# Moving one gate's conditioning product of a two-model chain from a TensorE chunk stream into a feed-forward loop on VectorE

## The diff under test

The two chunks of `ada_w_2[0]` that hold `g2` are no longer loaded in front, and their 128 small matmuls, the copy of their rows and the row broadcast ahead of the first feed-forward go. Instead the same 1024 columns are passed transposed as eight blocks of 128 x 1024 (`adaG`, 512 KB each). Each of the steps 1 to 8 of the first feed-forward takes one block: SyncE loads it to a single buffer behind the step's other loads, after the product that used the block before it, and VectorE multiplies it by the condition's row and sums, ahead of `hidden(g, 1, i)`. The gate is made from the resulting columns ahead of step 10. The first feed-forward's load loop is three rounds and two steps outside it, in place of four rounds; the semaphores of the high parts become one.

```diff
@@ -280,6 +280,8 @@
         halves = (modrow[:, 512:2560], ctx_in.rearrange("p t d -> p (t d)"))
+        single = modrow[:, 3584:4608]
+        acc2 = modcol[:, 2, :]
         crow = modrow[:, 2560:3584]
@@ -395,7 +397,7 @@
-            for c in range(12):
+            for c in range(10):
                 load(RL0 + c, A["ada_w_2"][c], CHUNK)
@@ -455,8 +457,8 @@
                 if d:
-                    before = 2 * (d - 1) + h + 1
-                    sp.wait_ge(ad_used, before if i is None else i * 4 + before)
+                    before = h + (1 if d == 1 else 29 if d == NF else 3 * d - 3)
+                    sp.wait_ge(ad_used, before if i is None else i * 6 + before)
                 else:
@@ -483,6 +485,13 @@
                     ada_load(c if l == 0 else NF, 0, i)
+                if l == 0 and 1 <= c <= 2:
+                    if c == 2:
+                        sp.wait_ge(ad_used, 5)
+                    sp.dma_start(single, A["adaG"][c - 1]).then_inc(ad1_in, 16)
+                elif l == 0 and i is not None:
+                    sp.wait_ge(ad_used, i * 6 + 3 * c - 1)
+                    sp.dma_start(single, A["adaG"][bass.ds(i * 2 + c - 1, 1)].rearrange("d p n -> p (d n)")).then_inc(ad1_in, 16)
@@ -490,9 +499,12 @@
                     sp.dma_start(CB("pool"), A["conb"][:, CONB["pool"][0]:CONB["pool"][1]]).then_inc(pool_in, 16)
-                with sp.Fori(0, (NF - 3) // 2) as i:
+                rounds = (NF - 3) // 2 - (l == 0)
+                with sp.Fori(0, rounds) as i:
                     for c in (3, 4):
                         ffn_step(l, c, i)
+                for c in range(2 * rounds + 3, NF):
+                    ffn_step(l, c)
             for n, (t, a) in enumerate(((0, 0), (0, 512), (1, 0), (1, 512))):
@@ -646,7 +658,6 @@
             nc.scalar.activation(modrow[:, 0:256], modrow[:, 2048:2304], ACT.Copy)
-            nc.scalar.activation(modrow[:, 256:512], modrow[:, 2816:3072], ACT.Copy)
@@ -808,18 +819,15 @@
                 ffn_step(l, 0)
-                rounds = (NF - 1) // 2 - l
-                with act.Fori(0, rounds) as i:
+                with act.Fori(0, (NF - 3) // 2) as i:
                     for c in (1, 2):
                         ffn_step(l, c, i)
-                for c in range(2 * rounds + 1, NF):
-                    ffn_step(l, c, None, c < NF - 1)
-                    if c == NF - 2:
-                        gate(6, 0)
+                ffn_step(l, NF - 2)
+                gate(4 + 2 * l, 2 - 2 * l)
+                ffn_step(l, NF - 1, None, l == 0)
...
             norm(3, after(3))
-            gate(4, 2)
             norm_out(3, 4)
@@ -1077,9 +1085,10 @@
-                done(dve, RL0 + NS * n + NS - 1)
-                m = modrow[:, 1536 + n * 768:1536 + (n + 1) * 768]
-                tt(m, ps[:, 0:2, :].rearrange("p b n -> p (b n)")[:, 0:768], m, ALU.add).then_inc(ada_ev, 1)
+                done(dve, RL0 + (5, 9)[n])
+                w = (768, 512)[n]
+                m = modrow[:, 1536 + n * 768:1536 + n * 768 + w]
+                tt(m, ps[:, 0:2, :].rearrange("p b n -> p (b n)")[:, 0:w], m, ALU.add).then_inc(ada_ev, 1)
@@ -1430,14 +1439,14 @@
                     if g:
-                        dve.wait_ge(w13_high, 4 * (g - 1) + n + 1 if i is None else i * 8 + (4 * (g - 1) + n + 1))
+                        dve.wait_ge(w_high, 6 * (g - 1) + n + 1 if i is None else i * 12 + (6 * (g - 1) + n + 1))
                     last = low(piece(w13L[s], n), piece(w13[s], n), piece(w13H[s], n))
...
                 if g:
-                    dve.wait_ge(w2_high, 2 * g if i is None else i * 4 + 2 * g)
+                    dve.wait_ge(w_high, 6 * g if i is None else i * 12 + 6 * g)
                 low(w2L[g % 2], w2[g % 2], w2H[g % 2]).then_inc(w2_split, 1)
@@ -1496,6 +1505,9 @@
                     ada_blocks(d, i, (3,), into)
+                if l == 0 and i is not None:
+                    dve.wait_ge(ad1_in, i * 32 + 16 * c)
+                    stt(single, single, 1.0, crow, ALU.mult, ALU.mult, accum_out=acc2[:, 7 + c:8 + c]).then_inc(ad_used, 1)
                 hidden(g, 1, i)
@@ -1506,21 +1518,24 @@
                 with dve.Fori(0, rounds) as i:
-                    link.enter(i, 9 - l)
+                    link.enter(i, 10 - 2 * l)
                     for c in (1, 2):
...
                     if l == 0:
-                        dve.wait_ge(ad_used, i * 4 + 6)
+                        dve.wait_ge(ad_used, i * 6 + 8)
                         link(nc.vector.tensor_copy(acc[:, bass.ds(i * 8 + 4, 8)], acc[:, 48:56]))
+                        link(nc.vector.tensor_copy(acc2[:, bass.ds(i * 2, 2)], acc2[:, 8:10]))
                 link.leave(rounds)
                 ffn_step(l, NF - 2)
+                if l == 0:
+                    tt(acc2[:, 0:8], acc2[:, 0:8], CB("ada1")[:, 48:56], ALU.add).then_inc(ad_cols, 1)
                 ada_biases(40 * l, 40 + 8 * l)
...
             ffn(0)
-            dve.wait_ge(ad_cols, 1)
+            dve.wait_ge(ad_cols, 2)
             modulation(acc[:, 0:16], V("nmix1"))
@@ -1585,11 +1600,11 @@
-            def gate_columns(n, c0, b0):
+            def gate_columns(n, cols, b0):
...
                 for k in range(KD):
-                    last = mm(ps[:, b0 + k // 4, (k % 4) * P:(k % 4 + 1) * P], acc[:, c0 + k:c0 + k + 1].to_broadcast([P, P]),
+                    last = mm(ps[:, b0 + k // 4, (k % 4) * P:(k % 4 + 1) * P], cols[:, k:k + 1].to_broadcast([P, P]),
                               ident, start=True, stop=True)
@@ -1785,7 +1800,7 @@
             queries(0)
-            for u, (a, b, c) in enumerate((((2,), (), (3,)), ((4,), (5,), (6,)), ((7,), (8,), (9,)), ((10,), (11,), ()))):
+            for u, (a, b, c) in enumerate((((2,), (), (3,)), ((4,), (5,), (6,)), ((7,), (8,), ()), ((9,), (), ()))):
                 scores(u)
@@ -2166,17 +2181,17 @@
                 if l:
-                    gate_columns(2, 40, 0)
+                    gate_columns(3, acc[:, 40:48], 0)
+                else:
+                    gate_columns(1, acc2[:, 0:8], 2)
                 ffn_step(l, NF - 1)
...
             pe.wait_ge(g_ev, 3)
-            gate_row(1, 10, 2)
             busy(0, 3)
...
             busy(0, 7)
-            pe.wait_ge(g_ev, 4)
             ffn(0)
-            gate_columns(1, 16, 2)
+            gate_columns(2, acc[:, 16:24], 2)
             busy(0, 6)
@@ -2303,6 +2318,7 @@
         "w_ada": by_column(a["w_ada"][0], 512), "ada_w_2": by_column(a["ada_w_2"][0], 512),
+        "adaG": a["ada_w_2"][0, :, 5 * D:].T.reshape(8, P, D),
         "adaT": a["ada_w_2"][1].T.reshape(12, 2, 2, P, D).swapaxes(2, 3).reshape(12, 2, P, 2 * D),
```

More of the change, by code:

```diff
@@ L69 @@
 for _n, _w in [("cosn", 512), ("sinn", 512), ("cosd", 128), ("nsind", 128), ("pool", 2048), ("rcos", 64),
-               ("rsin", 64), ("wmask", 512), ("ada1", 48)]:
+               ("rsin", 64), ("wmask", 512), ("ada1", 56)]:
     CONB[_n] = (_at, _at + _w)
@@ L80 @@
 RL0 = 26
-RO = RL0 + 12
+RO = RL0 + 10
 RE = RO + 2
@@ L330, in build @@
         ad_in = [sem(f"ad_in{n}") for n in range(2)]
-        ad_used, ad_cols, w13_high, w2_high = map(sem, ["ad_used", "ad_cols", "w13_high", "w2_high"])
+        ad1_in, ad_used, ad_cols, w_high = map(sem, ["ad1_in", "ad_used", "ad_cols", "w_high"])
         w13_in, w2_in = ([sem(f"{n}_in{s}") for s in range(2)] for n in ("w13", "w2"))
@@ L800, in ffn_step @@
                     if more and f == 0:
-                        high_pieces(w13H[s], w13[s], 4, (w13_in[s], at), w13_high)
+                        high_pieces(w13H[s], w13[s], 4, (w13_in[s], at), w_high)
                     elif more:
-                        high_pieces(w2H[s], w2[s], 2, (w2_in[s], at), w2_high)
+                        high_pieces(w2H[s], w2[s], 2, (w2_in[s], at), w_high)
                     n = 2 * g + f + 1
@@ L1454, in ada_biases @@
             def ada_biases(a, b):
-                dve.wait_ge(ad_used, b // 2)
+                dve.wait_ge(ad_used, 28 if b == 40 else 32)
                 tt(acc[:, a:b], acc[:, a:b], CB("ada1")[:, a:b], ALU.add).then_inc(ad_cols, 1)
@@ L2275 @@
     con, conb, oh = constants()
-    conb[:, CONB["ada1"][0]:CONB["ada1"][1]] = col(a["ada_b_2"][1])
+    conb[:, CONB["ada1"][0]:CONB["ada1"][1]] = col(np.concatenate([a["ada_b_2"][1], a["ada_b_2"][0, 5 * D:]]))
     kn = a["k_norm_w"][0]
```

## The computation

```python
def ada_mod(cond, w, b):
    m = jax.nn.silu(cond) @ w + b                # 1024 x 6144, of each layer
    return jnp.split(m[..., None, :], 6, axis=-1)
...
sh1, sc1, g1, sh2, sc2, g2 = ada_mod(c_2, ada_w_2[l], ada_b_2[l])
x = x + g1 * mixer(modulate(rms_norm(x), sh1, sc1))
h = modulate(rms_norm(x), sh2, sc2)
x = x + g2 * ((silu(h @ w1[l]) * (h @ w3[l])) @ w2[l])   # hidden size 2816
```

## The kernel as it stood

| what | value |
|---|---|
| time, median of 3 runs | 1707.94 us (1696.25 to 1709.42) |
| profiled execution: own time, span | 1703.66 us, 1701.8 us |
| TensorE busy | 1354.7 us (80%) |
| VectorE busy | 633.5 us (37%) |
| ScalarE busy | 284.5 us (17%) |
| DMA | 590.08 MB, 347 GB/s on average |
| granted TensorE clock, mean | 0.903 |
| chain that ended last | DMA 50%, TensorE 44%, VectorE 4%, ScalarE 2% |

### Its profile

The page is one execution under the profiler, slowest core; times in us unless marked ns, Lnnn a source line. Parts: engine busy times, 40 slices in busy tenths (PEclk is TensorE's granted clock), DMA queues, the critical chain, the costliest instruction groups (busy, mean ns, idle before and its releaser), DMA issues.

```text
span 1701.8 us, 23467 instructions
## 1 busy us (share of the span) xinstructions
PE 1354.7 (80%) x9991; PEld 839.4 (49%) x9991; DVE 633.5 (37%) x1109; ACT 284.5 (17%) x540; POOL 5.0 (0%) x10
## 2 busy tenths in 40 slices
PE   6898998767567656666665766577989999999997
PEld 4887854322122212221221222123757999989997
DVE  3547653501010100110010101004658878775555
ACT  2013320100000000000000000001343434443432
POOL 1000000000000000000000000000000000000000
PEclk9998999888788888877888788888999999999999
DMA  9989959999999999999999999998305887735551
GB/s 401 381 338 418 413 220 397 379 431 431 431 431 431 432 431 431 431 432 431 431 431 432 431 431 431 432 430 355 148 2 207 349 327 296 290 136 183 188 195 52
DMA packets 48563, 590.08 MB, mean 347 GB/s; under 512 B 5580, under 2 KB 8044, under 8 KB 9848
## 3 DMA queue, kind: packets, MB, share of 16 engines
q1 hardware_dynamic: 44912, 583.91, 82.2%
q10 hardware_dynamic: 3592, 5.31, 0.9%
HBM read 586.58 MB, written 2.62 MB: 346 GB/s over the span
## 4 chain that ended last, share of the span: by engine, by line
DMA 50%; PE 44%; DVE 4%; ACT 2%; issue 1%; SPq 0%; DVEq 0%; ACTq 0%
DMA ring<-in_w 46%; PE ps L2132 5%; PE ps L2127 5%; PE ps L2128 5%; PE ps L1638 4%; PE ps L1929 3%; PE ps L1950 3%; PE ps L1817 2%; PE ps L2141 2%; PE ps L2143 2%; PE ps L2142 2%; DMA ring<-in_w_in 2%; PE ps L1568 2%; DMA ring<-in_w_ada 2%; PE ps L2081 1%
## 5 line engine op out<-in xcount | busy, mean ns | idle before, releaser
L1929 PE MATMUL ps<-ring,mixT 128*32 128x512 f32 x2016 | 299.0, 729 | 164.6 <-DMA ring<-in_w 163.2
L1950 PE MATMUL ps<-ring,arena 128*32 128x512 f32 x1024 | 170.0, 799 | 110.3 <-DMA ring<-in_w 98.0
L1929 PEld LDWEIGHTS ps<-ring,mixT 128*32 128x32 f32 x2016 | 61.7, 121 | 376.5 <-issue 194.6
L858 DVE TENSOR_TENSOR ring_parts<-ring,ring_parts 128x1024 fp32r<-128x1024 f32 (+3 forms) x119 | 189.6, 1625 | 71.3 <-ACT ring_parts L793 70.9
L1234 DVE TENSOR_TENSOR arena<-arena,ps 128x512 f32<-128x512 f32 x16 | 11.0, 688 | 493.0 <-PE ps L1929 493.0
L2127 PE MATMUL ps<-mixT_parts,ring_parts 128*128 128x256 f32 x704 | 169.4, 281 | 0.6 <-issue 0.3
L2128 PE MATMUL ps<-mixT_parts,ring_parts 128*128 128x256 f32 x704 | 169.1, 280 | 0.0
L793 ACT ACTIVATE ring_parts<-ring 128x1024 fp32r<-128x1024 f32 x126 | 124.1, 1050 | 150.5 <-DMA ring<-in_f 150.5
L681 ACT ACTIVATE arena<-ps 128x512 f32<-128x512 f32 x16 | 9.6, 597 | 818.8 <-PE ps L1929 818.8
L1950 PEld LDWEIGHTS ps<-ring,arena 128*32 128x32 f32 x1024 | 32.8, 129 | 229.4 <-DMA ring<-in_w 147.2
L2127 PEld LDWEIGHTS ps<-mixT_parts,ring_parts 128*128 128x128 f32 x704 | 133.1, 189 | 2.1 <-issue 0.7
(11 more groups left out here) (393 smaller groups left out, 1467.6 us busy)
## 6 DMA issues: line engine op xcount, KB each, us to landing
ring<-in_w SPq DMA_DIRECT2D x190, 2048.0 KB, 25.8
ring<-in_f SPq DMA_DIRECT2D x22, 2048.0 KB, 7.6
ring<-in_w_ada SPq DMA_DIRECT2D x12, 2048.0 KB, 14.1
ring<-in_ada_w SPq DMA_DIRECT2D x12, 2048.0 KB, 14.8
ring<-in_f SPq DMA_DIRECT2D x22, 1024.0 KB, 6.9
modrow<-in_adaT SPq DMA_DIRECT2D x12, 1024.0 KB, 8.8
arena<-in_adaT SPq DMA_DIRECT2D x12, 1024.0 KB, 9.5
ring<-in_w_in SPq DMA_DIRECT2D x5, 2048.0 KB, 18.4
```

Of the source, the lines that this page charges most:

```text
L858: return tt(out.bitcast(F32R), v, hi, ALU.subtract)
L1929: last = mm(ps[rows[u], j, :], XeT[:, 2 * m + k, rows[u]], w[:, u, k * FE:(k + 1) * FE], start=(m == 0 and k == 0), stop=(m == 3 and k == 1))
L1950: last = mm(ps[rows[u], m, :], heT[:, k, rows[u]], w[:, u, m * 512:(m + 1) * 512], start=(k == 0), stop=(k == FE // P - 1))
```

## On the chip

Slower: a run takes 1.5% more time than it did.

The changed kernel takes 1730.97 us (median of 4 runs, 1724.07 to 1733.01) against 1705.79 us (1696.25 to 1709.42, 4 runs) before it: a ratio of 1.0154, 95% interval 1.0129 to 1.0179, so about 26 us slower. The forecast was 1720 us, 12 us slower than before, and the time lies just outside the range of 1706 to 1730 us. The profiled execution has a span of 1728.8 us, against 1701.8 us.

What follows compares the result with a forecast made beforehand. The prediction took TensorE to set the pace before the change and a load-queue loop of 19.3 us a step after it. The loop's 16 us less 3.5 us in front added 12 us: 1720 us, range 1706 to 1730 us.

Steps and rivals of the forecast that it cites:

- In front TensorE sets the pace, the chunks are worth their matmuls: End of attention: the two chunks are worth their matmuls, 1.88 us each, not some 10 us of transfer; 3.5 us off.
- The gate's move is about even: First feed-forward: moving the row broadcast from ahead of it to ahead of its last step costs about nothing.
- The queue closes a loop: First feed-forward: load, splitting, block product and the queue's wait form a loop of 19.3 us against 16.74 us a step.
- The strongest rival: First feed-forward: the queue's wait hides in VectorE's idle time, steps stay 16.7 us, only the front's gain remains: 1704 us.
- the loop's 16 us: First feed-forward: 2.5 us a step over six to seven steps, less the slack at the start, adds 16 us.
- a slack at the start: First feed-forward's first steps: some slack, given no size, was taken off the loop's added time.
- The 1 us in it for the bytes of the block: First feed-forward's load queue: 0.5 MB ahead of the gate/up weights adds 1 us to their 7.5 us load.

Runs made afterwards that it cites:

- the front's part alone: Changed kernel with the eight block loads and eight products left out, so the gate is its bias only: 1704.91 us, ratio 1.0010 to the kernel before.

## Afterwards

### Why the prediction was right in its mechanism and short in its size

**Main cause.** The changed kernel is 1.5% slower (1730.97 against 1705.79 us) because the one load queue issues the 512 KB block behind a wait for the previous step's block product, and the next gate/up weights stand behind it. That product comes late on VectorE, behind the splitting of the weights that the same queue delivered. So each step of the loop contains a whole load and a whole VectorE pass one after the other: rounds of 20.2 us in place of 16.7 us. With the new wait in the queue TensorE's buffer stood free for 6.9 us before the weights for it were issued. Two runs show the cause: with the block load alone moved behind the gate/up load the kernel took 1703.01 us, a ratio of 1.0008 (0.9985 to 1.0031) to the kernel before (1703.69 us on that chip); with the product alone moved to the start of the step, 1709.33 us, a ratio of 1.0031 (1.0009 to 1.0053). Both keep the block loads and the products.

**"In front TensorE sets the pace, the chunks are worth their matmuls": right in kind, but the clock took the gain back.** 3.5 us was forecast from two chunks of 1.88 us. The stretch of the attention that held them, from one chunk's product to the matmuls behind the last one, took 28.7 us before (178.05 to 206.79 us) and 25.9 us after (179.24 to 205.11 us), and 25.9 us in each of the five other traces without the chunks. So they were worth 2.9 us; the rest of the 3.8 us came back as waits, for the chain now passes through 0.96 and 0.33 us of VectorE's softmax, which the last chunk had covered. Right behind, the low clock (last section) cost 2.2 us up to the output projection and 1.0 us in its first matmuls: together more than the gain. From the start of the attention's steps to the end of the projection's first tile pair, 143.16 to 237.15 us before and 145.87 to 238.68 us after, the kernel still took 1.2 us less, because another 1.5 us had been saved ahead of the missing chunks: there the kernel before ran one chunk's product at the low clock (3.57 us against 2.37 us). There is one trace of the kernel before, so this 1.5 us may be chance. With the front's part alone the kernel took 1704.91 us, a ratio of 1.0010 (0.9986 to 1.0034) to the kernel before: no gain that can be measured.

**"The gate's move is about even": wrong by 1.4 us.** Its matmuls now stand in a loop in which TensorE has no free time. The round that holds them takes 18.13 us in place of 16.74 us, and it took 18.13 us in all six traces that have the gate there. The row broadcast that went had stood ahead of the first feed-forward, where nothing of it was on the chain: the lead over the kernel before did not grow there (2.0 us at the first matmuls behind the experts, 1.75 us at the first of the feed-forward). How large the lead is says nothing of the change: the six traces without the two chunks reach those first matmuls between 1181.5 and 1189.5 us, and the kernel before at 1186.7 us.

**"The queue closes a loop" (load, splitting, block product, the wait for it, the next load): right.** This was the step that gave the direction. The strongest rival (the wait ends early enough to hide, 1704 us) fell: that holds only when the product or the load is moved.

**The term that failed: the loop's 16 us, which came to 27.** The forecast had rounds of 19.3 us in place of 16.7 us, six or seven of them, less a slack at the start. Seven gate/up loads, those of steps 3 to 9, stood behind the new wait, and their seven rounds grew by 25.9 us, 3.7 us each in place of 2.5 us; the two rounds behind them grew by 1.1 us.

- Five rounds, from step 4 to step 9, were 20.2 us in the mean, 17.1 us more than before in all. The part from landing to the end of the product was right (10.3 us both). From the product's end to the weights' issue it took 0.7 to 1.1 us, not 0.5. The load took 8.0 to 10.3 us, 9.05 us in the mean, not 8.5. The 1 us in it for the bytes of the block can't be called too small or too large: with the block cut to 64 KB the load took 7.6 us, and with the whole block, in a run that moved only the pooling layer's loads, 8.2 us in the mean.
- The first two rounds grew by 8.8 us together, where the forecast took slack off. There was no slack: the first took 19.6 us. And the forecast missed that two loads of 1 MB for the pooling layer, which the queue used to issue early (1316.9 us), now stood behind the first wait too, and so directly ahead of the weights of step 3. These took 11.7 us to land, and 9.1 us with the two loads put ahead of the wait; by that run they are 3.7 of the 8.8 us.

The other two terms erred the same way. In the profiled execution the lead ahead of the loop was 1.4 us and not 3.5, and the gate cost 1.4 us and not nothing. So 27.0 us were added (1.4 off, 27.0 and 1.4 on) where the forecast added 12.5.

The Trainium skill, DMA: Bandwidth & Descriptors, section "Anatomy of one DMA — SWDGE (gpsimd) path", says that DMA engines do not wait on semaphores and that any such wait happens on the sequencer that issues. The trace agrees as far as it shows this: the gate/up weights of steps 5 to 9 went out 0.5 to 0.9 us after the block ahead of them, though the buffer for those of step 6 had been free for 6.9 us.

### What to carry to other kernels

Before a load is put into a queue that issues in order, ask when its wait ends and what stands behind it: a small load that waits late delays every large one after it. Go around the ring once (wait, issue, landing, the work that ends the next wait) and compare the sum with the step; if it is longer, issue the small load behind the large one or do its work early. Then look at one-time loads near the start of the loop, which the new wait may push into the worst place.

### What the runs showed of the hardware

In the changed kernel TensorE was granted the low clock for longer at the end of the attention. The windows view of the kernel before, 205 to 220 us (window, its length, busy us of TensorE, its weight loads, VectorE, ScalarE and GpSimd, granted clock, DMA share, GB/s):

```profile
205.00:210.00 5.00, 4.05 (x35) 3.64 (x32) 0.98 (x2) 0.81 (x1) 0.00 (x0) 1.00 1.01 424
210.00:215.00 5.00, 5.00 (x24) 4.34 (x24) 2.92 (x7) 0.87 (x1) 0.00 (x0) 0.66 1.01 426
215.00:220.00 5.00, 5.00 (x13) 2.28 (x12) 3.07 (x4) 1.33 (x4) 0.00 (x0) 1.00 0.92 344
```

and of the changed kernel, 200 to 220 us:

```profile
200.00:205.00 5.00, 4.06 (x81) 3.30 (x80) 3.83 (x10) 4.04 (x19) 0.00 (x0) 1.00 0.84 295
205.00:210.00 5.00, 4.89 (x25) 4.62 (x25) 0.74 (x2) 0.01 (x1) 0.00 (x0) 0.61 0.77 326
210.00:215.00 5.00, 5.00 (x22) 4.58 (x22) 2.40 (x7) 0.71 (x1) 0.00 (x0) 0.50 0.13 26
215.00:220.00 5.00, 5.00 (x11) 2.19 (x10) 3.59 (x4) 1.19 (x3) 0.00 (x0) 0.86 0.90 353
```

In both kernels the granted clock falls after a window in which TensorE was busy for 4.05 or 4.06 of 5 us; in the changed one it stays at 0.50, which is 1.2 GHz of 2.4, for a whole window. The last matmuls of the attention, ahead of the output projection, took 9.3 us in place of 7.1 us (206.79 to 213.93 us before, 205.11 to 214.45 us after), and the projection's first 16 matmuls 7.88 us in place of 6.87 us. Five of the six traces without the two chunks show this loss of 3.2 us (9.3 to 9.4 us, then 7.83 to 7.89 us). In the sixth, that of the block load moved behind, they took 7.1 and 6.88 us, as before the change. So the missing chunks do not always bring it, and that they cause it at all was not tested by a run.
